# The value projection of a unit in one dense run of eight products, ahead of variance, bonus and scores

### What does this kernel compute?

```python
def rwkv7_mixer(h, mu, w_rkvz, ..., v_first, v0, v1, v2):
    xm = h[None] + xx[None] * mu.astype(F32)[:, None, None, :]
    rkvz = jnp.einsum("pbtd,pde->pbte", xm[:4], w_rkvz)
    r, k, v, z = rkvz[0], rkvz[1], rkvz[2], rkvz[3]
...
    y = rwkv7_scan(r, decay, k, v, kk, a)
    mean = jnp.mean(y, axis=-1, keepdims=True)
    var = jnp.mean(jnp.square(y - mean), axis=-1, keepdims=True)
    y = ((y - mean) * lax.rsqrt(var + LNX_EPS)).reshape(b, t, MIX_WIDTH) * lnx_g + lnx_b
    bonus = jnp.sum(r * k * r_k.astype(F32), axis=-1, keepdims=True) * v
    y = y + bonus.reshape(b, t, MIX_WIDTH)
    return y, z, v_first
```

### Which lines change?

On TensorE, the V projection of unit `p + 1` stands in one run of eight products after both `turn_keys`, where it stood in pieces of three, two, one and two. The first three products thereby stand behind the second `turn_keys`, and the last two ahead of the scores instead of behind them; product 5 stands ahead of variance and bonus. On ScalarE, the evacuation of that projection stands ahead of the copy of the variance instead of behind it.

```diff
@@ -725,18 +725,14 @@
                 else:
                     turn_values(b, p)
                     turn_keys(b, p, 0)
-                    if inv:
-                        project(b, p + 1, PROJ_V, 0, 3)
                     turn_keys(b, p, 1)
                     if inv:
-                        project(b, p + 1, PROJ_V, 3, 5)
+                        project(b, p + 1, PROJ_V, 0, KC)
                     if p:
                         variance(b, p - 1)
                     if inv:
                         bonus_sum(b, p + 1)
-                        project(b, p + 1, PROJ_V, 5, 6)
                         scores(b, p + 1)
-                        project(b, p + 1, PROJ_V, 6, KC)
@@ -1009,11 +1005,11 @@
                     y_copy(b, p - 1)
                 if p >= 0:
                     turned(b, p)
+                if inv:
+                    project_evac(b, p + 1, PROJ_V)
                 if p >= 1:
                     act.wait_ge(S["b1_ready"], turn(BANK1, b, "var", p - 1) + 1)
                     act.copy(r_yd, bank[1][:, :]).then_inc(S["b1_free"], 1)
-                if inv:
-                    project_evac(b, p + 1, PROJ_V)
```

### What does the profiler show before the change?

One profiled execution on the slowest core, in us unless ns is written; L12 is line 12 of the kernel. 1 busy time (PEld: TensorE's weight loads), 2 busy tenths in 40 slices (PEclk: granted clock), 3 DMA queues, 4 the chain that ended last, 5 costly groups with the idle time before them and its releaser, 6 DMA issues.

```text
span 3745.8 us, 76696 instructions
## 1 busy us (share of the span) xinstructions
PE 3389.4 (90%) x33546; PEld 2031.9 (54%) x33546; DVE 1645.2 (44%) x3445; ACT 1264.9 (34%) x2356; POOL 278.4 (7%) x383
## 2 busy tenths in 40 slices
PE   2898799999899869999989887999998987999998
PEld 1554356666356436666646544666654653566663
DVE  7354544443235463444325445444422455444442
ACT  0343233333333323333324332343333333233332
POOL 0010100000011010000000101000000101000000
PEclk8999799999999979999999987999999998899999
DMA  7221211110321121101031211011112211110201
GB/s 315 69 69 68 69 30 43 48 48 30 108 63 55 49 69 48 45 28 48 30 125 46 103 46 47 25 48 48 47 60 83 69 69 46 47 48 25 65 30 51
DMA packets 269508, 230.46 MB, mean 62 GB/s; under 512 B 15548, under 2 KB 251256, under 8 KB 266104
## 3 DMA queue, kind: packets, MB, share of 16 engines
q1 hardware_dynamic: 266872, 217.18, 17.8%
q0 software_dynamic: 2304, 8.39, 0.6%
HBM read 208.76 MB, written 16.78 MB: 60 GB/s over the span
## 4 chain that ended last, share of the span: by engine, by line
PE 81%; DVE 11%; ACT 4%; issue 2%; DMA 1%; SPq 0%; DVEq 0%; ACTq 0%; another core or an unknown queue 0%
PE bank L550 20%; PE bank L424 14%; PE bank L517 8%; PE bank L500 5%; PE bank L649 4%; PE bank L636 4%; PE bank L645 3%; PE bank L457 3%; PE bank L421 3%; DVE xm L1357 2%; PE bank L561 2%; DVE arena L1440 2%; DMA xm<-in_ada_w 1%; PE bank L401 1%; PE bank L692 1%
## 5 line engine op out<-in xcount | busy, mean ns | idle before, releaser
L550 PE MATMUL bank<-xm,wring 128*128 128x512 f32 x2048 | 946.2, 607 | 33.8 <-DVE xm L1357 26.6
L550 PEld LDWEIGHTS bank<-xm,wring 128*128 128x128 f32 x2048 | 381.6, 193 | 504.8 <-issue 445.2
L424 PE MATMUL bank<-arena,wring 128*128 128x512 f32 x1280 | 580.1, 593 | 14.0 <-ACT xm L823 10.2
L424 PEld LDWEIGHTS bank<-arena,wring 128*128 128x128 f32 x1280 | 230.7, 190 | 259.1 <-issue 254.4
L517 PE MATMUL bank<-wring,yT 128*128 128x512 f32 x608 | 281.6, 627 | 30.5 <-DVE yT L1501 20.4
L986 ACT COPY arena<-bank 128x256 f32<-128x256 f32 x256 | 96.6, 377 | 489.1 <-PE bank L649 489.1
L1482 DVE COPY arena<-bank 128x64 f32<-128x64 f32 x256 | 57.6, 225 | 402.4 <-PE bank L682 398.4
L517 PEld LDWEIGHTS bank<-wring,yT 128*128 128x128 f32 x608 | 121.5, 201 | 190.5 <-issue 153.4
L1614 POOL COPY r_Q<-ident 128x512 f32<-128x512 f32 x160 | 98.2, 613 | 1634.5 <-PE bank L649 1626.7
L500 PE MATMUL bank<-wring,yT 128*128 128x512 f32 x416 | 216.4, 626 | 0.0
L649 PE MATMUL bank<-arena,r_Q 64*64 64x32 f32 x5120 | 206.9, 224 | 0.0
(11 more groups left out here) (270 smaller groups left out, 5204.1 us busy)
## 6 DMA issues: line engine op xcount, KB each, us to landing
wring<-in_rw_w_rkvz SPq DMA_DIRECT2D x128, 512.0 KB, 6.3
wring<-in_ev_w_in SPq DMA_DIRECT2D x96, 512.0 KB, 5.2
xm<-in_ada_w SPq DMA_DIRECT2D x16, 1536.0 KB, 11.8
wring<-in_ev_w_out SPq DMA_DIRECT2D x32, 512.0 KB, 7.9
wring<-in_rw_w_out SPq DMA_DIRECT2D x32, 512.0 KB, 4.4
xm<-in_x POOLq DMA_DIRECT2D x16, 512.0 KB, 5.3
arena<-in_x SPq DMA_DIRECT2D x16, 512.0 KB, 5.1
residual_scratch<-arena SPq DMA_DIRECT2D x4, 2048.0 KB, 7.5
```

Of the source, the lines that this page charges most:

```text
L424: mm = pe.matmul(pj[:, :], w[:, k, :], hT[:, k, 1:1 + TB], start=(k == 0), stop=(k == KC - 1))
L550: mm = pe.matmul(bank[1 if m == PROJ_Z else 0][:, :], w[:, k, :], xmv[MIX_OF[m]][:, k, :], start=(k == 0), stop=(k == KC - 1))
```

### How long did it take before?

| | |
|---|---|
| time, median of 3 runs | 3750.0 us (3747.28 to 3751.33) |
| the profiled execution: its time, its span | 3747.55 us, 3745.8 us |
| TensorE matmul (PE) busy | 3389.4 us, 90% |
| VectorE (DVE) busy | 1645.2 us, 44% |
| ScalarE (ACT) busy | 1264.9 us, 34% |
| the chain that ended last, by engine | PE 81%, DVE 11%, ACT 4%, issue 2% |
| products of the projections, L550, on that chain | 20% |
| mean granted TensorE clock | 0.944 of full speed |

### Did it help?

New time over old: 1.0346, so slower.

The changed kernel took 3882.14 us (median of four runs, 3864.78 to 3885.43) against 3748.79 us before: a ratio of 1.0346, with a 95% interval of 1.0314 to 1.0377. The forecast was 3795 us, with a range up to 3803.

The account below looks back on a forecast made before the run. The prediction took TensorE to bound the kernel up to the scores, then VectorE's masks and copies. Later scores cost 4 x (6 x 1.72 + 0.9) = 45 us over 3748.79 us before, hence 3795 us, range 3780 to 3803.

Parts of the forecast that it names:

- The step that failed: Between scores and first chunk's copy: TensorE has little of its own to do, so the last two V products there were off the path.
- The strongest counter-case of the prediction: At the scores: VectorE's operands release them, the earlier key turn's wait equals two products; about 3750 us, within 0.2% given 0.04.

### Why was the prediction right in its way and wrong in its size?

The direction was right, and the mechanism that it gave is there. It said that moving the last two V products from behind the scores to ahead of them delays the scores, and with them VectorE's masks and the next chunk, by 1.72 us in six periods of a block and by about 0.9 us in the first, 45 us in all. The traces before and after show the scores 1.72 us later. With the moved order kept, but the gap behind the scores filled with two products of constants, the periods at full clock were 1.71 us longer than before (59.15 against 57.44 us), the first 0.86 us: 44 us of the 55 us by which that kernel was slower.

The step that failed is the one that took the gap for a place off the path, in which TensorE "has little of its own to do". The sum priced only what the two products cost where they went, and nothing for what they left behind. In the 4.55 us between the end of the scores and the first chunk's copy they were 1.6 of TensorE's 4.08 busy us. Without them it is busy for 2.45 us, and in five of seven periods the granted clock fell to half, in the last microsecond or so of the gap or within 1.2 us behind it. Before, it fell there in none; only the seventh period lost its clock, 9 us later and behind another wait. That is the main cause of the measured outcome: the periods of the four blocks grew by 136 us, of which 44 are the delay, and the other 91 come with some 233 us more at half clock.

The runs separate the two. With the two products left out and everything else as in the kernel before, so that nothing was delayed and there was less to do, the time rose from 3748 to 3885 us. With the changed order and the gap filled it was 3803 us. So two products that compute nothing of use made the changed kernel about 79 us faster. With the two products alone put back behind the scores it was 3724 us.

The Trainium skill bears on this in "TensorE: Matmul & The Clock Gate", section "HAM oscillation — how this bites in real kernels", which tells of a loop whose waits bring TensorE to the lower clock, so that each next burst starts slow. This trace agrees in the slow start behind a wait, as in the fifth period of the first block (clock 1.00 in the gap, 0.50 in the 10 us from 1.2 us behind it), though TensorE was not idle in that wait, but busy for 2.45 of 4.55 us. The page reckons the loss as half of the time at half clock, which by this case's rows (the 233 us more in the periods, each period's length times twice its missing clock) would be an estimate of 117 us; the measurement, 91 us, decides.

The strongest counter-case of the prediction, that an earlier second key turn pays the delay back through the operands, did not come about in the ordinary period, whose scores start when TensorE reaches them. It is real only in the first period of a block: with the two products put back that one took 56.50 us instead of 57.36.

The prediction does not mention the clock. Its range, 3780 to 3803 us, fits only if the clock in the periods stays as in the trace before (1.00 in six of seven). That trace is of a schedule in which the gap was filled, and the change emptied it.

What stays open: why two of the seven periods of the changed kernel keep their full clock behind the same gap, and why the last of the seven, which has fewer projections, shows a clock of 0.89 before, of 1.00 with the two products put back, and of 0.83 with the gap filled. All three have a filled gap and the same second wait of 3.3 us for ScalarE in it, with TensorE busy for about 1.5 us. No run isolates that, and it is a large part of why the time was missed by 10 us and more in each of the experiments too.

### What carries over to other kernels?

Work of an engine that sits in a wait of its own may be worth more than its place suggests: here 1.6 us of TensorE work in a gap of 4.55 us made the difference between six and two of seven periods at full clock. When a change takes work out of a gap of TensorE, price the time behind the gap at half clock as a case of its own, and look at the granted clock by period, since the page's mean (0.944 against 0.920) hardly shows where it is lost. If products must come earlier, fill what they leave, or move those that leave no gap: six products in a run and two behind the scores was the best order measured, 3724 us.

### What did the runs show of the hardware that had not been expected?

- The granted clock fell without a long pause of TensorE: in the gap shown of the changed kernel its idle pieces were at most 0.83 us each (0.64, 0.62 and 0.83 us by the timeline), and it was busy for 2.45 of 4.55 us. The fall came 1.2 us behind the gap, while it was busy again, and lasted about 10 us. In two of the five periods that lost the clock it came about 1 us before the gap's end.
- A period of the changed kernel that lost its clock for about 10 us was 4.57 us longer than one that kept it (63.71 against 59.14 us).
- Products of an identity with a constant mask, whose result nobody reads, held the clock in six periods of seven at 1.00, as the real ones did before the change.
